# Hybrid DeltaNet, Hyena and attention backbone: activation table sets loaded by hand, 32x32 block transposes on VectorE, and a score maximum in one operation

## The edit

It makes four edits.

- ScalarE's table sets are loaded by hand: one set that holds both Ln and Exp, and one that holds SiLU and Sin. The square root of the filter norm becomes Exp(-0.5 Ln(x)), which also replaces VectorE's reciprocal of 128x512.
- The inverse `Xm` is no longer corrected by products of its own. `level_p` and `subtract_x` go, and `Xm` is made from `XT` by a transpose on VectorE of 32x32 blocks (`turn_x`), at each level and for the start (where TensorE transposed and ScalarE copied).
- `level_pt` and `subtract_xt` work by direction: each waits for the mask, the product or the subtraction of its own direction only, in a bank of its own.
- The scores' scaling, mask and row extremum (with the sink) are one VectorE operation, of the negated scores with a minimum; the exponentials take scale -1.

```diff
-        FILTER_PE, FILTER_DVE, FILTER_ACT = 5, 6, 4
+        FILTER_PE, FILTER_DVE, FILTER_ACT = 5, 5, 4
...
-        score_ready, score_read = sem("score_ready"), sem("score_read")
+        score_ready = sem("score_ready")
...
-        FILTER_DVE_AFTER = [4, 8, 10, 15, 16, 18]
+        FILTER_DVE_AFTER = [4, 8, 10, 15, 18]
...
-        def both(ap, lv, by_source):
-            b = 1 << lv
-            first = 0 if by_source else b
-            return spread(ap, first, [HW + b - 2 * first, DIRS], [2 * b, HW // 2 // b], [1, b])
-        def both_packed(bank, lv):
-            b = 1 << lv
-            return spread(bank[:, 0:HW], 0, [HW // 2, DIRS], [b, HW // 2 // b], [1, b])
...
-                        pe.wait_ge(score_read, base + n - SC_BUFS + 1)
+                        pe.wait_ge(max_ready, base + n - SC_BUFS + 1)
...
-                def turn_x0(u, d):
-                    pe.wait_ge(xt0_ready, count_of(layer, u, 2, d))
-                    for h in range(DN_HEADS):
-                        for hf in HALF:
-                            last = T.matmul(ps[d][hf, h * CHUNK:(h + 1) * CHUNK],
-                                            XT[hf, x_of(layer, u), d, h * CHUNK:(h + 1) * CHUNK],
-                                            con[hf, K_ID + hf.start:K_ID + hf.stop], start=True, stop=True)
-                    last.then_inc(x0_turned, 1)
                 def level_b(i, lv):
...
-                        if lv == 1:
-                            pe.wait_ge(x0_copied, count_of(layer, i, 2, d))
-                        else:
-                            pe.wait_ge(x_done, count_of(layer, i, UPPER - 1, lv - 2))
+                        pe.wait_ge(x_turned, count_of(layer, i, 2 * UPPER, 2 * (lv - 1) + d))
...
-                def level_p(i, lv):
-                    pe.wait_ge(b_masked, count_of(layer, i, 2 * UPPER, 2 * lv - 1))
-                    if lv > 1:
-                        pe.wait_ge(xt_done, count_of(layer, i, UPPER, lv - 2))
-                    if lv == UPPER:
-                        return
+                def level_pt(i, lv):
...
+                        pe.wait_ge(b_masked, count_of(layer, i, 2 * UPPER, 2 * (lv - 1) + d))
...
-                            at = (d * DN_HEADS + h) * CHUNK // 2
...
-                                last = T.matmul(packed(ps[2][hf, at:at + CHUNK // 2], lv),
-                                                XT[hf, x_of(layer, i), d, c_],
-                                                off_block(Bl[hf, (lv - 1) * DIRS + d, c_], lv, d, True),
-                                                start=True, stop=True)
-                    last.then_inc(p_ready, 1)
-                def level_pt(i, lv):
-                    for d in range(DIRS):
-                        for h in range(DN_HEADS):
-                            c_ = slice(h * CHUNK, (h + 1) * CHUNK)
-                            at = (d * DN_HEADS + h) * CHUNK // 2
-                            for hf in HALF:
-                                last = T.matmul(packed(ps[3][hf, at:at + CHUNK // 2], lv),
+                                last = T.matmul(packed(ps[2 + d][hf, h * CHUNK // 2:(h + 1) * CHUNK // 2], lv),
...
-                    last.then_inc(pt_ready, 1)
+                        last.then_inc(pt_ready, 1)
...
-                    pe.wait_ge(xt_done, count_of(layer, i, UPPER, UPPER - 1))
+                    pe.wait_ge(xt_done, count_of(layer, i, 2 * UPPER, 2 * UPPER - 1))
...
-                for d in range(DIRS):
-                    turn_x0(0, d)
...
-                    level_p(i, 1)
...
-                    level_p(i, 2)
...
-                    level_p(i, 3)
...
-                    level_p(i, 4)
...
-                    level_p(i, 5)
...
-                    if more:
-                        for d in range(DIRS):
-                            turn_x0(i + 1, d)
...
+            def logs_and_exps():
+                A.preload_act_table_set("natural_log_exp_and_others")
+            def silus_and_sines():
+                A.preload_act_table_set("silu_and_others")
+            silus_and_sines()
             def rms(lo, m, with_mod=False):
...
+            logs_and_exps()
...
             def filter_step(layer, n):
...
-                    A.activation(hnorm[:, :], ps[4][:, :], ACT.Sqrt, bias=eps_col).then_inc(filter_act, 1)
+                    link(A.activation(hnorm[:, :], ps[4][:, :], ACT.Ln, bias=eps_col))
+                    A.activation(hnorm[:, :], hnorm[:, :], ACT.Exp, scale=-0.5).then_inc(filter_act, 1)
...
-                    link(A.activation(st[:, b, 2:3], rows[:, 24 + h:25 + h], ACT.Exp, bias=st[:, b, 0:1]))
-                    A.activation(sc[:, b, 0:keys], sc[:, b, 0:keys], ACT.Exp, bias=st[:, b, 0:1],
+                    link(A.activation(st[:, b, 2:3], rows[:, 24 + h:25 + h], ACT.Exp, bias=st[:, b, 0:1], scale=-1.0))
+                    A.activation(sc[:, b, 0:keys], sc[:, b, 0:keys], ACT.Exp, bias=st[:, b, 0:1], scale=-1.0,
...
+                silus_and_sines()
...
-                def copy_x0(u, d):
-                    ac.wait_ge(x0_turned, count_of(layer, u, 2, d))
-                    A.copy(Xm[:, d, :], ps[d][:, 0:HW]).then_inc(x0_copied, 1)
...
-                for d in range(DIRS):
-                    copy_x0(0, d)
...
-                    if more:
-                        for d in range(DIRS):
-                            copy_x0(i + 1, d)
...
+                    if n == 13:
+                        logs_and_exps()
...
+                if not last_layer:
+                    silus_and_sines()
...
+                    logs_and_exps()
...
+                    silus_and_sines()
...
+            logs_and_exps()
...
-                elif n == 4:
-                    ve.wait_ge(filter_act, at_act + 4)
-                    V.reciprocal(hnorm[:, :], hnorm[:, :]).then_inc(filter_dve, 1)
...
-                    ve.wait_ge(filter_dve, layer * FILTER_DVE + 5)
+                    ve.wait_ge(filter_act, at_act + 4)
...
-                        if lat:
-                            band = con[:, K_BAND + qt * N_TOK:K_BAND + (qt + 1) * N_TOK]
-                            V.scalar_tensor_tensor(out=sc_n, in0=bank[:, :], scalar=HEAD ** -0.5, in1=band,
-                                                   op0=ALU.mult, op1=ALU.add).then_inc(score_read, 1)
-                        else:
-                            V.tensor_scalar(sc_n[:, 0:keys], bank[:, 0:keys], HEAD ** -0.5, None,
-                                            ALU.mult).then_inc(score_read, 1)
+                        band = con[:, K_BAND + qt * N_TOK:K_BAND + qt * N_TOK + keys]
+                        V.tensor_tensor_reduce(sc_n[:, 0:keys], bank[:, 0:keys], band, -HEAD ** -0.5,
+                                               rows[:, 24 + h:25 + h], ALU.add, ALU.min,
+                                               st_n[:, 0:1]).then_inc(max_ready, 1)
...
-                    if n < len(todo):
-                        ve.wait_ge(score_read, base + n + 1)
-                        reduced = link.later(V.tensor_reduce(st_n[:, 3:4], sc_n[:, 0:keys], X_AXIS, ALU.max))
...
-                    if n < len(todo):
-                        ve.wait_ge(dve_chain, reduced)
-                        V.tensor_scalar(st_n[:, 0:1], st_n[:, 3:4], rows[:, 24 + h:25 + h], -1.0, ALU.max,
-                                        ALU.mult).then_inc(max_ready, 1)
...
+                link(V.tensor_scalar(rows[:, 24:24 + SW_HEADS], rows[:, 24:24 + SW_HEADS], -1.0, None, ALU.mult))
...
-                def subtract_x(i, lv):
-                    ve.wait_ge(p_ready, count_of(layer, i, UPPER - 1, lv - 1))
-                    if lv == 1:
-                        ve.wait_ge(x0_copied, count_of(layer, i, 2, 1))
-                    else:
-                        ve.wait_ge(x_done, count_of(layer, i, UPPER - 1, lv - 2))
-                    x = both(Xm[:, :, :], lv, True)
-                    V.tensor_tensor(x, x, both_packed(ps[2], lv), ALU.subtract).then_inc(x_done, 1)
+                def turn_x(i, lv):
+                    for d in range(DIRS):
+                        if lv:
+                            ve.wait_ge(xt_done, count_of(layer, i, 2 * UPPER, 2 * (lv - 1) + d))
+                        else:
+                            ve.wait_ge(xt0_ready, count_of(layer, i, 2, d))
+                        V.transpose(Xm[:, d, :], XT[:, x_of(layer, i), d, :]).then_inc(x_turned, 1)
...
                 def subtract_xt(i, lv):
-                    ve.wait_ge(pt_ready, count_of(layer, i, UPPER, lv - 1))
-                    if lv > 1:
-                        ve.wait_ge(xt_done, count_of(layer, i, UPPER, lv - 2))
-                    else:
-                        ve.wait_ge(xt0_ready, count_of(layer, i, 2, 1))
-                    x = both(XT[:, x_of(layer, i)], lv, False)
-                    V.tensor_tensor(x, x, both_packed(ps[3], lv), ALU.subtract).then_inc(xt_done, 1)
+                    for d in range(DIRS):
```

(19 more changed lines are left out.)

## The program it belongs to

```python
def rms_norm(x, g):
    y = xf * lax.rsqrt(jnp.mean(xf * xf, axis=-1, keepdims=True) + RMS_EPS)
...
def gated_delta_chunked(q, k, v, g, beta, s0):      # chunks of 64 tokens, 6 heads of 64, two directions
...
    a_mat = jnp.where(strict, jnp.einsum('bhncd,bhnsd->bhncs', kb, k) * decay, 0.0)
    sol = lax.linalg.triangular_solve(a_mat + jnp.eye(DN_CHUNK, dtype=jnp.float32), rhs, left_side=True, lower=True, unit_diagonal=True)
...
def window_attention_latent(q, k, v, kc, vc, sink):
...
    s_loc = jnp.where(valid[None, :, None, None], s_loc, NEG_INF)
    s_ctx = jnp.einsum('bnqhgd,bkhd->bnhgqk', qb, kc.astype(jnp.float32))
    p = jax.nn.softmax(jnp.concatenate([s_loc, s_ctx, s_sink], axis=-1), axis=-1)
...
for layer in range(DEPTH):
    hx = modulate(rms_norm(x, norm_mix_g[layer]), mod_x[0], mod_x[1])   # and hc from the context
    px = split_columns(hx @ w_in[layer])
    # delta rule in both directions, long convolution (its filter from a small sine network), attention
    x = x + mod_x[2] * (jnp.concatenate([dn_x, hy_x, sw_x], axis=-1) @ w_out[layer])
    hx2 = modulate(rms_norm(x, norm_ffn_g[layer]), mod_x[3], mod_x[4])
    x = x + mod_x[5] * (swiglu(hx2, ...) if layer % 2 == 0 else moe_swiglu(hx2, ...))
    # the context takes the same steps in layer 0
return rms_norm(x, final_norm_g)
```

## The kernel as it stood

| | before |
|---|---|
| time, median of 3 (lowest to highest) | 2644.86 us (2638.71 to 2652.11) |
| profiled execution: its time, its span | 2648.16 us, 2646.4 us |
| TensorE matmul busy over the span | 2376.7 us (90%), granted clock 0.95 |
| VectorE busy, ScalarE busy | 593.9 us (22%), 373.7 us (14%) |
| attention, layer 0, 285 to 385 us | TensorE 85.33 us busy, clock 0.91; ScalarE 61.13; VectorE 51.01; DMA 239 GB/s |
| attention, layer 1, 1310 to 1366 us | TensorE 38.55 us busy, clock 0.77; ScalarE 31.46; VectorE 29.24; DMA 1 GB/s |
| delta rule, layer 0, 420 to 560 us | TensorE 133.71 us busy, clock 0.88; VectorE 54.13; ScalarE 16.93 |
| delta rule, layer 1, 1392 to 1540 us | TensorE 136.85 us busy, clock 0.90; VectorE 59.96; ScalarE 20.50 |
| projections and dense part, 640 to 1080 us | TensorE 433.57 us busy, clock 0.99 |
| experts, 1600 to 2600 us | TensorE 908.84 us busy, clock 0.99; DMA share 0.98, 382 GB/s |

### Its profile

The page is one execution under the profiler, slowest core; times in us unless marked ns, Lnnn a source line. Parts: engine busy times, 40 slices in busy tenths (PEclk is TensorE's granted clock), DMA queues, the critical chain, the costliest instruction groups (busy, mean ns, idle before and its releaser), DMA issues. The chain is left out here.

```text
span 2646.4 us, 39364 instructions
## 1 busy us (share of the span) xinstructions
PE 2376.7 (90%) x16531; PEld 1260.0 (48%) x16532; DVE 593.9 (22%) x1374; ACT 373.7 (14%) x696; POOL 102.2 (4%) x122
## 2 busy tenths in 40 slices
PE   6999898979999999999679988889999887889996
PEld 4443358963444444446448974324443232334443
DVE  2432443421112122334334422001010110100011
ACT  3100441111100000021161112100010000010012
POOL 0000002100200000000011100000000000000000
PEclk8999987979999999999879988999999999999998
DMA  9314671002312122214100018999989999999884
GB/s 338 75 54 174 254 225 32 4 2 64 99 64 82 61 96 73 80 56 98 37 1 4 4 54 327 409 410 413 359 284 411 412 411 410 413 410 413 307 336 190
DMA packets 211873, 525.75 MB, mean 199 GB/s; under 512 B 35681, under 2 KB 89144, under 8 KB 211337
## 3 DMA queue, kind: packets, MB, share of 16 engines
q1 hardware_dynamic: 210841, 521.13, 53.2%
q0 software_dynamic: 880, 2.36, 0.3%
HBM read 522.38 MB, written 1.05 MB: 198 GB/s over the span
## 5 line engine op out<-in xcount | busy, mean ns | idle before, releaser
L1288 PE MATMUL bank<-hT,ring 128*128 128x512 f32 x704 | 306.8, 597 | 4.7 <-ACT hT L1536 4.7
L1429 PE MATMUL bank<-ring,work 128*64 128x512 f32 (+2 forms) x1104 | 259.7, 537 | 25.4 <-issue 11.4
L1336 PE MATMUL bank<-hT,ring 128*128 128x512 f32 (+1 forms) x704 | 263.5, 535 | 0.0
L1288 PEld LDWEIGHTS bank<-hT,ring 128*128 128x128 f32 x704 | 134.6, 192 | 175.4 <-issue 173.5
L1336 PEld LDWEIGHTS bank<-hT,ring 128*128 128x128 f32 x704 | 133.3, 190 | 127.4 <-issue 122.6
L2437 DVE TENSOR_TENSOR work<-work,bank 128x512 f32<-128x512 f32 (+1 forms) x42 | 26.5, 642 | 734.9 <-PE bank L1429 734.9
L1429 PEld LDWEIGHTS bank<-ring,work 128*64 128x64 f32 (+1 forms) x1104 | 103.4, 149 | 174.2 <-issue 152.9
L1455 PE MATMUL bank<-ring,work 128*64 128x512 f32 (+1 forms) x576 | 159.7, 597 | 18.0 <-DMA ring<-in_moe_w_down 18.0
L1429 PE MATMUL bank<-work 128*64 128x512 f32 (+1 forms) x576 | 160.0, 598 | 11.3 <-DMA work<-in_moe_w_up 8.7
L1298 PE MATMUL bank<-work,ring 128*128 128x512 f32 x352 | 152.7, 592 | 0.0
L1429 PE MATMUL bank<-qz,work 128*64 128x512 f32 (+2 forms) x560 | 139.9, 553 | 9.0 <-DMA qz<-in_moe_w_gate 6.9
(11 more groups left out here) (313 smaller groups left out, 2422.3 us busy)
## 6 DMA issues: line engine op xcount, KB each, us to landing
ring<-in_moe_w_down SPq DMA_DIRECT2D x144, 512.0 KB, 14.2
ring<-in_moe_w_gate SPq DMA_DIRECT2D x126, 512.0 KB, 13.5
ring<-in_moe_w_up SPq DMA_DIRECT2D x108, 512.0 KB, 13.1
work<-in_moe_w_up SPq DMA_DIRECT2D x108, 512.0 KB, 14.1
ring<-in_w_mod SPq DMA_DIRECT2D x96, 512.0 KB, 6.6
qz<-in_moe_w_gate SPq DMA_DIRECT2D x90, 512.0 KB, 13.4
work<-in_moe_w_down SPq DMA_DIRECT2D x72, 512.0 KB, 13.1
ring<-in_w_in SPq DMA_DIRECT2D x38, 512.0 KB, 5.2
```

The costliest lines, as they stand in the source:

```text
L1288: last = T.matmul(ps[2 * ft + which][:, lo:N_TOK], wide(sg + which)[:, k, ft * P:(ft + 1) * P], hT[:, k, lo:N_TOK], start=(k == 0), stop=( ...
L1336: last = T.matmul(ps[n % 4][:, t0:N_TOK], wide(s)[:, k, half * P:(half + 1) * P], hT[:, k, t0:N_TOK], start=(k == 0), stop=(k == KT - 1))
L1429: last = T.matmul(ps[bank + (0 if narrow else c)][r_, 0:w], xg[:, kt, r_], tiles[:, k, c * w:(c + 1) * w], start=(kt == 0), stop=(kt == KT ...
```

## Measured

The kernel now needs 2.5% less time.

| | before | after |
|---|---|---|
| time, median of 4 (lowest to highest) | 2641.78 us (2638.04 to 2652.11) | 2579.19 us (2573.44 to 2584.76) |
| ratio to before, 95% interval | | 0.9753 (0.9723 to 0.9783) |
| span of the profiled execution | 2646.4 us | 2582.1 us |
| ScalarE busy, TensorE busy | 373.7, 2376.7 us | 303.0, 2329.9 us |
| ScalarE table loads | 61 | 10 |

The kernel became about 63 us faster. The dense part and the experts, which the change hardly touches, agree within 0.7 us; the delta stages of unchanged code do not, as the experiments show.

The account below looks back on a forecast made before the run. TensorE was taken to bound the delta rule, the ScalarE, VectorE and TensorE chain layer-1 attention. Savings of 35 + 34 + 9 = 78 us off 2644.86 gave about 2567, shaded to 2570 us, range 2540 to 2612.

Parts of the forecast that it names:

- 35 in the delta rule: Delta rule, both layers: TensorE's instruction stream sets the pace; 73 us removed less 38 us new idle time, net gain 35 us.
- 34 in attention: Attention, both layers: 31 us of table loads plus some 20 us for the maximum, counted at two thirds: 34 us.
- 9 at the norms: Norms: 6.4 us for one load between Ln and Exp in each of five, more at the head norm: 9 us.
- The forecast's step: Attention: the ScalarE, VectorE and TensorE chain is the limit in layer 1; 12 head norms lose two 1.283 us loads each, 31 us.
- The one-operation maximum: Attention: the maximum of 0.593 us and its small follower leave the chain of 36 jobs, some 20 us if all counted.
- the 73 us: Delta rule: TensorE busy time of the removed product and turn, 36.6 us per layer, 73 us in both.
- the 38 us: Delta rule: new TensorE idle time from waiting at each level, about 1 us in 40 levels, less direction overlap: 38 us.
- the unlikely way to a slower kernel: Delta stages: waits sink the clock towards 1.2 GHz, costing 95 us against 78 saved, 2662 us; slower given chance 0.03.
- the forecast had left this part as it was: Experts: TensorE or the DMA queues are full there, so the stage stays as it is, with no saving.

## Looking back

### Why the prediction was right in its total, and wrong in what the delta rule would give

The kernel went from 2641.78 to 2579.19 us, a ratio of 0.9753; 2570 had been forecast, from 78 us of savings (35 in the delta rule, 34 in attention, 9 at the norms). 62.6 us came. The two large terms missed in opposite directions, so that the total lies nearer to its forecast than either of them is in part luck.

**The main cause of the outcome is the table loads that left the attention stages.** Every head norm there ran Ln and then Exp, each with a table load of 1.283 us; one set holds both functions, and the 61 loads of the kernel became 10. With the tables loaded by hand, the filter norm by Ln and Exp that goes with it, and nothing else changed, the kernel took 2588.39 us, a ratio of 0.9806, and attention fell from 115.7 to 104.4 us in layer 0 and from 71.9 to 47.3 us in layer 1. The forecast's step, that these loads lay on the chain of ScalarE, VectorE and TensorE, was right. Of the 54.2 us between the two profiled executions 35.9 lie in attention and 8.3 in the norms and projections; the other 10.0 lie in the two delta stages, whose code was the same, and no run tells whether the tables gave them.

**Its size was too small, because in layer 1 the clock rose as well.** Twelve loads are 15.4 us there, and 24.6 went: 13.3 us of TensorE's idle time and 11.3 of its busy time. The same 180 matmul records took 51.84 us before and 40.51 with the tables by hand, at a granted clock of 0.74 and 0.90. The forecast counted loads, and put the gain in clock that came with fewer gaps at nothing. In layer 0, where TensorE was busier and the clock went only from 0.87 to 0.89, 11.3 of 15.4 us arrived. That the default of this clock is throttled and activity releases it is what the Trainium skill has ("TensorE: Matmul & The Clock Gate", Part 1); attention of layer 1 agrees, by 0.74 to 0.90.

**The one-operation maximum was over-counted beside the tables.** Without the hand-loaded tables it gave 4.8 us in layer 0 and 4.3 to 6.7 in layer 1, where the old attention code took 71.9 us in one kernel and 69.5 in another. On top of them it gave 4.9 and 0.7. In layer 1 the maximum then took 2.7 us from TensorE's idle time (6.8 to 4.1), but its busy time rose by 2.0 (40.51 to 42.48) as the clock went from 0.90 to 0.86. With the loads gone there was little idle time left to save: TensorE was busy 42.48 of 46.60 us in layer 1 and 94.36 of 99.50 in layer 0. Tables and maximum together gave 41.5 us, 34 had been forecast.

**The delta rule is the step that failed: 35 us forecast, 16.3 measured in the profiled execution, 15.6 (about 9 to 22) with that edit alone.** The forecast took TensorE's time down by 73 us, the busy time of the removed products, and gave 38 us back as new idle time. In the profiled executions TensorE's busy time fell by 36.4 us (307.0 to 270.6) and its idle time rose by 20.1 (30.0 to 50.1). The failed term is the 73 us, for two reasons; the 38 us was too large as well.

First, the busy times of groups overlap, because one product starts before the last has ended; in the kernel after, a product of one group and one of another both ran from 436.27 to 436.49 us. In layer 0 before, the groups of the delta stage add up to 196.4 us where TensorE was busy for 159.1. The removed ones had 36.6 us, but TensorE ran nothing else beside them for only 28.0 of those, and for 26.9 in layer 1: 54.8 us in both and not 73. The idle time was over-counted by as much, 38 against 20.1, so these two errors cancel: by my estimate 34.7 us (54.8 less 20.1) would have been left at an unchanged clock. That this is the forecast's net 35 is luck.

Second, the remaining work ran at a lower clock. The forecast spoke of a sinking clock only as the unlikely way to a slower kernel. It did sink, moderately:

| delta stage, layers 0 and 1 | length, us | clock | length x clock, summed |
|---|---|---|---|
| kernel before | 175.1, 161.9 | 0.87, 0.90 | 298 |
| old stage, tables by hand | 164.8, 162.2 | 0.91, 0.88 | 293 |
| old stage, tables by hand, inverse delayed within its slack | 159.4, 160.3 | 0.96, 0.90 | 297 |
| kernel after | 159.6, 161.1 | 0.84, 0.79 | 261 |
| new stage and maximum, automatic tables | 152.3, 162.5 | 0.89, 0.78 | 262 |
| new stage alone | 161.0, 162.0 | 0.83, 0.79 | 262 |
| new stage, subtract and transpose interleaved | 146.4, 147.0 | 0.88, 0.84 | 252 |

Length times clock is what the stage would take at full clock if TensorE set all of its time. By it the old stages come to 296 us on average and the new to 262, 34 us less. In real time the averages are 327.9 and 319.5 us, only 8 less, as the mean clock fell from 0.90 to 0.82. In layer 1 nothing was left: old and new stages all took 160.3 to 162.5 us, apart from the interleaved one.

**What the waits cost was tested by taking half away.** In the changed kernel VectorE subtracts for both directions and then transposes both, so the first transpose stands behind a subtraction that it doesn't need. With the two interleaved, the wait fell from 30.6 to 14.3 us, the clock rose to 0.88 and 0.84, and the delta stages fell by 27.3 us; the kernel took 2551.61 us, a ratio of 0.9669 (0.9648 to 0.9691). 16.3 us of waiting were worth 27.3 us of time. Length times clock fell by 9 us only, so much of this gain is clock.

**What stays open is how directly idle time lowers the clock.** With the waits filled by products that nobody reads, the kernel took 2567.40 us, a ratio of 0.9729 (0.9707 to 0.9750) that overlaps that of the change. The clock was 0.92 in the delta stage of layer 0, but 0.80 in that of layer 1, where a stretch at the lower level lasted while TensorE was busy. Three extra VectorE operations at each level, meant to add waits to the old stage, stayed hidden in its slack. That the new stage runs at a lower clock is shown by six stages against six (0.82 against 0.90 on average; within a layer they overlap once, 0.89 against 0.87 in layer 0). The clock fell more often, too: counting those that reach in from outside, each old stage has 3 or 4 stretches at 1.2 GHz, each new one 6 to 8, and each of the two interleaved ones 4. That the waits are the reason is made likely by the interleaved order, not settled: a thinner stream of products could do it as well, and no run separates the two. The same old products ran at 0.87, 0.91 and 0.96 in layer 0, a spread of 15.7 us, so no single pair of traces can settle a difference of this size.

**The norms gave less than forecast.** The stages outside attention, delta rule and experts gave 5.5 us where 9 had been forecast, for a load between Ln and Exp in each norm; with the last norm it is 6.5. The expert part took 996.9 us both times, though nine loads left it and one came in: they ran beside weights that streamed at a DMA share of 0.98, and the forecast had left this part as it was.

### What to carry to other kernels

Where ScalarE alternates between functions inside a chain of small dependent operations, put them in one table set: a load of 1.283 us there was worth 0.9 us in layer 0, where TensorE was busier, and about 2 us in layer 1. Where TensorE sets the pace, work taken from it in exchange for a wait is not a trade at par: the busy times of groups overlap and can't all be saved, and the clock can sink. Multiply each stage's length by its granted clock, before and after, to see whether the work went and the clock took it back. When a helper engine handles two independent halves, let it finish one half before it starts the other, if the consumer can start on it.

### What the runs showed of the hardware

- The granted clock of a stage differs from run to run for the same TensorE instructions: the old delta stage of layer 0 took 175.1, 164.8 and 159.4 us at 0.87, 0.91 and 0.96, with two stretches of some 20 us at 1.2 GHz in the first, one in the second and none in the third. (The third had three more VectorE operations at each of its levels 1 to 4.)
- The clock can stay at 1.2 GHz while TensorE is busy: with the waits filled it did so for 54 us in layer 1, and for 37 of them TensorE had no idle time.
- VectorE's transpose of 128x384 f32 in 32x32 blocks took 554 ns, as much as a subtraction of the same size (554 ns in the kernel before).
- An Exp or Ln starts right after its table load, and the load right after the operation before it: the Ln at 1345.88 us follows the load at 1344.59, which took 1.28, and the next load starts at 1346.59, where the Ln ends at 1346.57. The Trainium skill gives 1283 ns for two functions in different sets ("ScalarE activation tables: per-element evaluation and per-set limits", What a function is on this engine), and this trace agrees, with 1283 ns for every load. The Trainium skill also gives about 2.66 us for a switch, load and drain together ("ScalarE: Activation LUTs", What ACT_TABLE_LOAD costs); no such drain is seen here, and the measurement decides.
